# Expert-stage entry: where the samples' root comes from, who adds their shift, and when the rank sums run

**Profiler page.** The page is one execution under the profiler, slowest core; times in us unless marked ns, Lnnn a source line. Parts: engine busy times, 40 slices in busy tenths (PEclk is TensorE's granted clock), DMA queues, the critical chain, the costliest instruction groups (busy, mean ns, idle before and its releaser), DMA issues.

```text
span 1452.7 us, 23039 instructions
## 1 busy us (share of the span) xinstructions
PE 1298.2 (89%) x9490; PEld 1056.1 (73%) x9490; DVE 628.2 (43%) x1210; ACT 257.0 (18%) x358; POOL 172.7 (12%) x292
## 2 busy tenths in 40 slices
PE   5999999999989889879999669988999889999844
PEld 4777777777789867668887557887777668887634
DVE  3644444585722437433222179876121433222117
ACT  3412121343111210200000063201010300000003
POOL 0012112210000200035300210000000010000021
PEclk8899999999979979889999869968999789999986
DMA  8467557602111424559999462696421259999633
GB/s 345 194 256 290 215 223 289 260 25 62 45 41 37 143 62 135 220 188 353 393 373 356 146 259 58 116 184 188 167 73 72 94 210 357 345 354 348 265 108 145
DMA packets 109637, 290.39 MB, mean 200 GB/s; under 512 B 40368, under 2 KB 66736, under 8 KB 85744
## 3 DMA queue, kind: packets, MB, share of 16 engines
q1 hardware_dynamic: 101024, 256.68, 50.0%
q0 software_dynamic: 8528, 32.51, 6.4%
HBM read 243.23 MB, written 45.93 MB: 199 GB/s over the span
## 4 chain that ended last, share of the span: by engine, by line
PE 50%; DVE 6%; DMA 4%; SPq 2%; issue 2%; ACT 2%; POOL 0%; DVEq 0%; POOLq 0%; ACTq 0%
PE acc L1230 17%; PE acc L835 11%; PE acc L1238 9%; PE acc L1513 4%; PE acc L1396 2%; DVE xT L2565 1%; SPq L761 1%; PE acc L1173 1%; DVE zT L2489 1%; ACT zT L1614 1%; DMA big<-ys,row_of 1%; SPq L753 1%; DMA s_y<-big 1%; DVE big L2555 1%; DMA yT<-xs,token_of 1%
## 5 line engine op out<-in xcount | busy, mean ns | idle before, releaser
L835 PE MATMUL acc<-hT,ring 128*128 128x288 f32 x1280 | 321.0, 411 | 7.7 <-DVE hT L1930 7.7
L835 PEld LDWEIGHTS acc<-hT,ring 128*128 128x128 f32 x1280 | 242.6, 191 | 80.2 <-issue 15.4
L1230 PEld LDWEIGHTS acc<-zT,ring 128*128 128x128 f32 x2176 | 253.8, 196 | 23.8 <-issue 13.4
L1230 PE MATMUL acc<-zT,ring 128*128 128x128 f32 x2176 | 255.0, 279 | 9.0 <-DVE zT L2534 5.5
L1238 PE MATMUL acc<-ring,zT 128*128 128x512 f32 x272 | 124.9, 602 | 9.9 <-DVE zT L2489 6.1
L2489 DVE TENSOR_TENSOR zT<-zT,acc 128x256 f32<-128x256 f32 x32 | 13.5, 421 | 202.2 <-ACT zT L1614 202.2
L1238 PEld LDWEIGHTS acc<-ring,zT 128*128 128x128 f32 x272 | 48.9, 189 | 65.6 <-issue 63.3
L835 PE MATMUL acc<-yT,ring 128*128 128x288 f32 x384 | 94.3, 407 | 0.0
L835 PEld LDWEIGHTS acc<-yT,ring 128*128 128x128 f32 x384 | 72.6, 190 | 20.3 <-issue 0.5
L1614 ACT ACTIVATE zT<-acc 128x256 f32<-128x256 f32 x32 | 12.3, 385 | 388.4 <-PE acc L1230 388.4
L2497 DVE COPY yT<-acc 128x1024 f32<-128x1024 f32 x32 | 39.2, 1224 | 88.0 <-PE acc L1238 88.0
(11 more groups left out here) (469 smaller groups left out, 1626.6 us busy)
## 6 DMA issues: line engine op xcount, KB each, us to landing
ring<-in_w SPq DMA_DIRECT2D x102, 1024.0 KB, 8.3
ring<-in_w_mod_mix SPq DMA_DIRECT2D x24, 1024.0 KB, 10.8
ring<-in_w_mod_ffn SPq DMA_DIRECT2D x24, 1024.0 KB, 8.7
ring<-in_w_in SPq DMA_DIRECT2D x16, 1024.0 KB, 12.9
ys<-yT SPq DMA_DIRECT2D x32, 512.0 KB, 9.2
ring<-in_glu SPq DMA_DIRECT2D x8, 1024.0 KB, 8.5
ys<-S SPq DMA_DIRECT2D x2, 2048.0 KB, 20.9
big<-in_s SPq DMA_DIRECT2D x8, 512.0 KB, 5.7
```

Source lines behind the costliest of these rows:

```text
L835: mm = pe.matmul(ps[:, b, 0:HT], w[:, k, :], rhs[:, k, HT * b:HT * b + HT], start=(k == 0), stop=(k == KD - 1))
L1230: mm = pe.matmul(acc[:, H_ACC, x, P * f:P * (f + 1)], wv[:, f, k, :], xt[:, k, :], start=(k == 0), stop=(k == KD - 1), skip_group_check=True)
```

**Starting point.**

| what | value |
|---|---|
| time, median of 3 runs | 1452.92 us (1450.63 to 1453.22) |
| profiled execution: its time, its span | 1454.42 us, 1452.7 us |
| mean granted TensorE clock | 0.921 of full speed |
| busy share of the span | PE 89%, PEld 73%, DVE 43%, ACT 18%, POOL 12% |
| entry of layer 0, from 600.0 to 613.5 us | PE busy 12.79 us, DVE 7.11, ACT 5.74, POOL 2.54; clock 0.62 |
| entry of layer 0, from 613.5 to 628.0 us | PE busy 3.85 us, DVE 8.18, ACT 4.45, POOL 3.29; clock 0.67 |

**Reference program.**

```python
hn = rmsnorm(x, norm_ffn[i]) * (1.0 + scale) + shift     # scale, shift: per sequence
lg = t @ w_rg + b_rg                                     # 4 groups, the best one is taken
le = (t @ w_re + b_re).reshape(-1, 4, 4)                 # 4 experts in it, the best 2 are taken
hid = silu(t @ w1[e]) * (t @ w3[e]) * comb[e]
out = sum over e of hid @ w2[e]                          # 16 experts
```

**Modification.** The samples' root is summed by one product over the packed rows (constant column 92 against the sample columns of `rt_rows`), first at the entry, in place of eight products over the squares. ScalarE takes that root before the tokens' root. GpSimd keeps only the difference of shifts; VectorE multiplies it by the root and adds it to the sample columns before its routing chain. TensorE transposes tiles 0 to 2, then runs the rank sums, then transposes tiles 3 and 4.

```diff
@@ TensorE, route
+                ps = begin(f"srt{layer}")
+                pe.matmul(ps[:, 0, 0:TS], bc(cst[:, MISC, 92], 1, P), rt_rows[:, SEQ:T], start=True, stop=True).then_inc(
+                    acc_full, 1)
                 ps = begin(f"rt{layer}")
                 for t in range(5):
                     mm = pe.matmul(ps[:, 0, 32 * t:32 * t + 21], rt_rows[:, P * t:P * t + P], cst[:, MISC, 72:93],
                                    start=True, stop=True, skip_group_check=True)
                 mm.then_inc(acc_full, 1)
-                token_rows_of(*tiles[0])
-                ps = begin(f"srt{layer}")
-                for k in range(KD):
-                    mm = pe.matmul(ps[:, 0, 0:TS], ones[:, :], zT[:, k, SEQ:T], start=(k == 0), stop=(k == KD - 1))
-                mm.then_inc(acc_full, 1)
-                for tile in tiles[1:4]:
+                for tile in tiles[0:3]:
                     token_rows_of(*tile)
-                pe.wait_ge(pool_order, at(f"hs{i}"))
-                token_rows_of(*tiles[4])
 
                 pe.wait_ge(one_hots_ready, 3 * layer + 1)
                 ps = begin(f"rk{layer}")
...
                 pe.matmul(ranks[:, :, 0:5], cst[:, TRIU, :], rtv["chosen"][:, :, 1:6], start=False, stop=True,
                           skip_group_check=True).then_inc(acc_full, 1)
+                token_rows_of(*tiles[3])
+                pe.wait_ge(dve_drained, at(f"hs{i}"))
+                token_rows_of(*tiles[4])
@@ ScalarE, rows_out
+                act.wait_ge(acc_full, filled(f"srt{layer}"))
+                act.activation(rb[:, 0:TS], buf(f"srt{layer}")[:, 0, 0:TS], ACT.Sqrt, bias=small[:, 0:1],
+                               scale=1.0 / D).then_inc(act_drained, up(act_drained, f"read:srt{layer}"))
+                act.wait_ge(act_drained, now(act_drained))
                 act.wait_ge(acc_full, filled(f"rt{layer}"))
                 act.activation(rtv["r5"], flatbuf(f"rt{layer}", 5, 32)[:, :, 20], ACT.Sqrt, bias=small[:, 0:1],
                                scale=1.0 / D).then_inc(act_drained, up(act_drained, f"root{layer}"))
-                act.wait_ge(act_drained, now(act_drained))
-                act.wait_ge(acc_full, filled(f"srt{layer}"))
-                act.activation(rb[:, 0:TS], buf(f"srt{layer}")[:, 0, 0:TS], ACT.Sqrt, bias=small[:, 0:1],
-                               scale=1.0 / D).then_inc(act_drained, up(act_drained, f"read:srt{layer}"))
@@ VectorE, moe
+                dve.wait_ge(pool_order, at(f"dsh{i}"))
+                dve.wait_ge(act_drained, at(f"read:srt{layer}"))
+                shifts, inputs = rb[:, TS:T].rearrange("p (k n) -> p k n", k=KD), hT[:, :, SEQ:T]
+                step(tt(shifts, shifts, bc(rb[:, 0:TS], 1, KD), ALU.mult))
+                tt(inputs, inputs, shifts, ALU.add).then_inc(dve_drained, up(dve_drained, f"hs{i}"))
                 dve.wait_ge(act_drained, at(f"root{layer}"))
@@ GpSimd, sample_shifts
-                step(tt(shifts, bc(modT[:, m, 0:KD, 1:9], 3, LS), bc(bc(modT[:, m, 0:KD, 0], 2, NSEQ), 3, LS),
-                        ALU.subtract))
-                pool.wait_ge(act_drained, at(f"read:srt{i // 2}"))
-                shifts, inputs = rb[:, TS:T].rearrange("p (k n) -> p k n", k=KD), hT[:, :, SEQ:T]
-                step(tt(shifts, shifts, bc(rb[:, 0:TS], 1, KD), ALU.mult))
-                tt(inputs, inputs, shifts, ALU.add).then_inc(pool_order, up(pool_order, f"hs{i}"))
+                tt(shifts, bc(modT[:, m, 0:KD, 1:9], 3, LS), bc(bc(modT[:, m, 0:KD, 0], 2, NSEQ), 3, LS),
+                   ALU.subtract).then_inc(pool_order, up(pool_order, f"dsh{i}"))
```

**Predicted.** TensorE's queue was taken to bound the entry, then the stores; gains of 2.5 us in layer 0 and 3.6 in layer 1, about 6 together, less a little for the clock, gave 1447.2 us, range 1444.0 to 1450.2.

**After the run.** The kernel now needs 0.51% less time.

The kernel with the change took 1443.19 us (median of 20 runs, 1432.58 to 1453.43). The kernel before, run beside it as often, took 1450.32 us (1440.89 to 1458.72). The ratio is 0.9949, 95% interval 0.9928 to 0.9969: about 7.4 us less (0.0051 x 1450), with 4.5 to 10.4 inside the interval. The three runs of before that the prediction started from (median 1452.92) lay 2.6 us above the median of the twenty.

The account below looks back on a forecast made before the run.

Parts of the forecast that it names:

- TensorE's queue is the bound: Expert-stage entry: samples' sum 3.31 us and last four tiles 5.66 us delay rank sums; the change removes nearly all 3.31.
- The scan comes 0.35 us later: VectorE at the entry: two additions of about 0.6 us each, mostly hidden waiting for the tokens' root; scan at 608.4.
- the rank sums are back 8.45 us after the packed rows: Layer 0 entry: rank sums back by 609.1 instead of 613.5 us, so `token_of` about 4 us sooner in each layer.
- The gather also waits for the stores of token rows: Gather at the entry: last store had 1.3 us to spare in layer 0, 2.2 in layer 1; stores become the bound.
- The last tile comes only 1.2 us sooner in layer 0 and 1.4 in layer 1: Entry gain limited by stores: 1.3 + 1.2 = 2.5 us in layer 0, 2.2 + 1.4 = 3.6 in layer 1.
- A little is lost to the clock: Experts behind the entry: a little taken off the gain for TensorE's clock, low here; no separate size given.
- The way to the other side: First expert: idle time ahead of rank sums keeps clock low, losing some 4 us a layer, about 1455 us; slower 0.05.

**Why the prediction was right in mechanism and low in size.**

The main cause is TensorE's queue at the entry of the expert stage. Before, the samples' sum of squares took eight products and 3.31 us of that queue, ahead of four tiles of transposes and the rank sums; the change takes it from one product over the packed rows, in 0.45 us. With that part of the change alone, the two entries were 7.34 us shorter at the first expert's first gate (ScalarE's first operation on its products), and the kernel took 0.9932 of its time before (0.9903 to 0.9960); the whole change gained 7.29 us there and took 0.9949 (0.9928 to 0.9969). All times of the entry are counted from the end of ScalarE's copy of the packed rows. When the eight products were put back at the place of the one, the first gather of token rows returned to 19.05 us in layer 0, against 19.01 before and 15.88 with one product, and the time to 0.9981 (0.9951 to 1.0011). In layer 1 it returned only to 18.57 us, against 20.82 before and 16.56 with one product: the products took their time again (3.65 us), but more of the forty transposes ran at full clock (5.90 us in all, against 7.68 before), and why the clock came back sooner there stays open.

The prediction said 1447.2 us, a gain of about 6 us less a little for the clock, in a range from 1444.0 to 1450.2. Measured were 1443.19 us, just below the range. Point by point:

- *TensorE's queue is the bound, and the rank sums wait behind it, not for VectorE's scan.* Right. Before, the scan ended at 7.38 us after the packed rows and its sums were read only at 12.86.
- *The scan comes 0.35 us later, the rank sums are back 8.45 us after the packed rows.* Right: 0.29 us later, and 8.44. VectorE's two additions were put at 0.6 us each and took 0.69; most of that lay in a wait for the tokens' root, as was said. `token_of` came 4.42 and 5.57 us sooner, where about 4 was said.
- *The gather also waits for the stores of token rows, and these become the bound.* Right. With the whole change the gather is released by the last store, 0.80 us after `token_of`. With ScalarE's last two copies cut to a quarter, the gather came 0.82 us sooner in layer 0, released by `token_of`.
- *The last tile comes only 1.2 us sooner in layer 0 and 1.4 in layer 1, so the gain at the gather is 2.5 + 3.6 = about 6 us.* This is the step that failed: the term was too small. The two tiles behind the rank sums were priced at 1.42 us each, their time before, at half clock. In layer 0 the granted clock was back at full (1.00) about 7.7 us after the packed rows, where before it came back at about 11.1, and the sixteen transposes of the two tiles took 1.91 us together, as they did in layer 1. ScalarE's copies of the token rows ended 2.27 us sooner than before in layer 0 (11.63 against 13.90) and 2.50 in layer 1 (12.42 against 14.92), not 1.2 and 1.4, and the gather came 3.60 and 4.73 us sooner, 8.33 in all. Why the clock came back sooner was not tested.
- *A little is lost to the clock.* Right in sign: the first expert's first products took 0.13 and 0.26 us longer. The prediction had no term for the other loss: in layer 1 the first gather took 0.69 us longer from its issue to TensorE's first use of it. Of 8.33 us, 7.29 were left at the first gate.
- *The way to the other side, a clock kept low for 4 us a layer,* did not happen. The clock rose 4.5 and 4.6 us after the first expert's start in the two layers, and 4.3 and 4.0 us after it before.
- The starting point was also high: 1452.92 us was the median of three runs, 1450.32 that of twenty. Of the 4.0 us between forecast and result, 2.6 are this and 1.4 are the size of the gain (7.1 us between the medians, 5.7 in the forecast).

What the prediction did not see is how little the reordering adds. It credited the root and the order together. With the rank sums put back behind all five tiles and the rest of the change kept, the gather came 0.47 and 0.23 us later, but the first gates were reached 0.31 us sooner in sum: 0.25 us later in layer 0 and 0.56 sooner in layer 1. Three things take the order's gain back. Rank sums ahead of the last two tiles make `token_of` earlier but hold those tiles, and their stores, until VectorE's scan is done (ScalarE's last copy ends at 11.63 us instead of 10.78 in layer 0), so the gather mostly changes the thing that it waits for. In layer 1 the gather itself took 5.30 us with the new order and 4.75 with the old one. And a first expert that starts sooner does so at half clock: in layer 0 the clock rose 28.2 us after the packed rows, whether the expert began at 22.85 us (with ScalarE's last two copies cut to a quarter), 23.65 (the whole change) or 24.13 (the old order), and its first products took 9.94, 9.56 and 9.33 us.

Moving the shift's product and sum to VectorE brings about half a microsecond at the gather in layer 0. With the shift back on GpSimd the scan came 0.52 us later there and 0.08 us later in layer 1. Before, GpSimd's two operations of 1.27 us lay beside two VectorE operations that took 1.36 and 1.17 us, and 0.33 and 0.18 us after the change, but VectorE was waiting for TensorE's rank sums behind them anyway. The Trainium skill's GPSIMD Engine Reference (Key points) says that GpSimd contends with VectorE instructions that have two inputs in SBUF, its on-chip memory; this case's traces agree for the one slowed operation of VectorE's chain when the shift ran on GpSimd beside it, which reads two such inputs and took 0.70 us instead of 0.26, while the one just before it, with an input in TensorE's accumulator, kept its 0.26.

What stays open: the 0.69 us of the slower first gather in layer 1 was seen with the whole change and with the shift on GpSimd (5.30 and 5.34 us from issue to use; 4.37 to 4.75 in the other kernels), and nothing here says why. The traces with one product reached the first entry at 591 to 593 us, those with eight at 597 to 601 us, at a granted clock of 0.95 against 0.86 to 0.88 between 400 and 500 us. The code is the same up to there, there is one trace for each kernel, and the difference is not seen between the totals of before and after beyond what the entries account for. In the traces of before and after it was nearly gone again by the second entry: from layer 0's first gate to layer 1's packed rows, before took 504.71 us and after 511.76. Where it comes from was not tested.

**What to carry to other kernels.**

Look for sums that a queue already holds in another form: the packed rows had the sum that eight products made again, and taking those out was worth as much as the whole change. Where two conditions release a step, compute both: moving work so that one comes sooner at the cost of the other gains at most the slack between them. Here the last store had about 1.3 us to spare in layer 0 with the old order, the new order held it back by 0.85, and the gather gained 0.47. And price a piece of TensorE work at the clock that it will have at its new time, not at the one in its old row: the same tile took 1.42 us and 0.95 us.

**What the runs showed of the hardware.**

- TensorE's granted clock has two levels in these windows, 0.50 and 1.00 of full speed (1.2 and 2.4 GHz). The Trainium skill's TensorE: Matmul & The Clock Gate (What's actually happening) names the same two states; the traces agree, slices between them being those in which it changed.
- Starting work sooner did not bring the clock up sooner. In layer 0 of all five kernels with the one-product root it fell 14.5 us and rose 28.2 us after the packed rows, though the first expert started anywhere from 22.85 to 24.25 us. In layer 1 of the same five it was not at one time: it fell at 14.8 to 15.8 us and rose at 28.5 to 29.4, the kernel with the earliest fall rising first, and not the kernel whose expert started first (at 23.53 us; the others at 24.3 to 24.8). A microsecond gained in front of a rise that stays where it is was worth about half: in layer 0, 0.80 us of an earlier start became 0.42 us.
- The total of one and the same kernel follows the mean granted clock: the slowest of twenty executions of the kernel after (1453.43 us) had 0.917, the fastest (1432.58 us) 0.935. Differences of a few microseconds were better read from the entry's own times in the trace than from a few totals.
